# Last scattering summed by the matrix engine, buffers given back earlier, gelu moved to VectorE

**Trace summary.** One profiled execution on the slowest core, in us unless ns is written; L12 is line 12 of the kernel. 1 busy time (PEld: TensorE's weight loads), 2 busy tenths in 40 slices (PEclk: granted clock), 3 DMA queues, 4 the chain that ended last, 5 costly groups with the idle time before them and its releaser, 6 DMA issues.

```text
span 1706.7 us, 22589 instructions
## 1 busy us (share of the span) xinstructions
PE 1644.5 (96%) x8847; PEld 1393.6 (82%) x8847; DVE 1357.1 (80%) x1216; ACT 982.6 (58%) x858; POOL 322.0 (19%) x398
## 2 busy tenths in 40 slices
PE   8999999999999999999999999999999999999995
PEld 8787879999888787788788788788788888887884
DVE  4778774554587887688899888898888898888896
ACT  4124424443333443577677677777777776777773
POOL 7817510890423751000000000000000000000000
PEclk9999999999999999999999999999999999999998
DMA  9431366555444135599999899999999998999992
GB/s 286 141 124 56 124 224 204 189 177 188 125 136 149 56 124 219 202 377 374 334 372 367 299 379 377 340 369 337 334 377 349 352 374 319 361 378 335 376 370 79
DMA packets 224741, 454.63 MB, mean 266 GB/s; under 512 B 7322, under 2 KB 69836, under 8 KB 224636
## 3 DMA queue, kind: packets, MB, share of 16 engines
q1 hardware_dynamic: 223024, 448.33, 73.9%
q0 software_dynamic: 1504, 4.82, 1.0%
q10 hardware_dynamic: 108, 0.03, 0.0%
HBM read 452.09 MB, written 1.05 MB: 266 GB/s over the span
## 4 chain that ended last, share of the span: by engine, by line
PE 79%; DVE 13%; POOL 5%; ACT 2%; issue 1%; DMA 0%; POOLq 0%; DVEq 0%; SPq 0%; ACTq 0%
PE bank L1070 74%; DVE split L1672 3%; PE bank L1537 2%; ACT split L828 1%; DVE h_t L2050 1%; PE bank L1154 1%; PE bank L1513 1%; PE bank L1311 1%; PE bank L1301 1%; DVE lk L1742 1%; POOL stat L675 1%; DVE xr L1826 0%; DVE work L1785 0%; PE bank L1161 0%; DVE xi L1826 0%
## 5 line engine op out<-in xcount | busy, mean ns | idle before, releaser
L1672 DVE TENSOR_TENSOR split<-raw,split 128x2048 fp32r<-128x2048 f32 x336 | 768.3, 2292 | 109.7 <-ACT split L828 109.0
L828 ACT ACTIVATE split<-raw 128x2048 fp32r<-128x2048 f32 x336 | 645.4, 1923 | 198.8 <-PE bank L1070 198.8
L1070 PE MATMUL bank<-split,xe_h 128*128 128x512 f32 x1792 | 578.4, 394 | 11.4 <-DVE split L1672 10.1
L1070 PEld LDWEIGHTS bank<-split,xe_h 128*128 128x128 f32 x1792 | 337.1, 188 | 87.9 <-DVE split L1672 16.0
L1070 PE MATMUL bank<-split,xe_l 128*128 128x512 f32 x896 | 349.5, 390 | 0.0
L1070 PE MATMUL bank<-split,et_h 128*128 128x512 f32 x896 | 286.4, 390 | 0.0
L674 POOL TENSOR_SCALAR stat<-stat 128x1 f32<-128x1 f32 (+1 forms) x10 | 2.6, 260 | 1155.1 <-DVE stat L2078 1004.9
L1070 PEld LDWEIGHTS bank<-split,et_h 128*128 128x128 f32 x896 | 168.2, 188 | 34.7
L1070 PEld LDWEIGHTS bank<-split,xe_l 128*128 128x128 f32 x896 | 168.9, 188 | 33.2
L1070 PE MATMUL bank<-split,et_l 128*128 128x512 f32 x448 | 174.3, 389 | 0.0
L1664 DVE TENSOR_TENSOR split<-raw,split 128x2048 fp32r<-128x2048 f32 x33 | 78.4, 2379 | 82.1 <-ACT split L820 82.0
(11 more groups left out here) (416 smaller groups left out, 2378.2 us busy)
## 6 DMA issues: line engine op xcount, KB each, us to landing
raw<-in_moe_w_gate_dram SPq DMA_DIRECT2D x112, 1024.0 KB, 6.4
raw<-in_moe_w_up_dram SPq DMA_DIRECT2D x112, 1024.0 KB, 6.5
raw<-in_moe_w_down_dram SPq DMA_DIRECT2D x112, 1024.0 KB, 6.2
raw<-in_w_in_dram SPq DMA_DIRECT2D x36, 1024.0 KB, 5.2
raw<-in_ffn_w_gate_dram SPq DMA_DIRECT2D x11, 1024.0 KB, 5.5
raw<-in_ffn_w_up_dram SPq DMA_DIRECT2D x11, 1024.0 KB, 5.4
raw<-in_ffn_w_down_dram SPq DMA_DIRECT2D x11, 1024.0 KB, 5.2
raw<-in_w_o_dram SPq DMA_DIRECT2D x8, 1024.0 KB, 5.0
```

Source lines behind the costliest of these rows:

```text
L828: act.activation(whi[(N_SPLIT + j) % SPLIT], raw[s], ACT.Copy).then_inc(S("hi_full"), 1)
L1070: ins = pe.matmul(dst, lhs, rhs, start=start, stop=stop)
L1672: dve.tensor_tensor(wlo[m], raw[s], whi[m].bitcast(F32), ALU.subtract).then_inc(S("lo_full"), 1)
```

**Old kernel.**

| | us |
|---|---|
| median of 3 runs (lowest to highest) | 1709.21 (1706.1 to 1712.06) |
| the profiled execution, time | 1708.41 |
| the profiled execution, span | 1706.7 |
| PE busy / DVE busy / ACT busy / POOL busy | 1644.5 / 1357.1 / 982.6 / 322.0 |

**Computes.**

```python
def layer_norm(x, g, b):
    mu = jnp.mean(x, axis=-1, keepdims=True)
    var = jnp.mean(jnp.square(x - mu), axis=-1, keepdims=True)
    return (x - mu) * lax.rsqrt(var + LN_EPS) * g + b

def swiglu(x, wg, wu, wd):                     # float32 throughout
    return (jax.nn.silu(x @ wg) * (x @ wu)) @ wd

def moe_ffn(x, router, wg, wu, wd):            # x: 256 tokens x 1024; 8 experts, 1024 -> 3584 -> 1024
    top_val, top_idx = lax.top_k(x @ router, TOP_K)          # TOP_K = 2
    top_w = jax.nn.softmax(top_val, axis=-1)
    out = jnp.zeros((256, 1024))
    for e in range(N_EXPERTS):
        gate_e = jnp.sum(jnp.where(top_idx == e, top_w, 0.0), axis=-1)
        out = out + gate_e[:, None] * swiglu(x, wg[e], wu[e], wd[e])
    return out

for l in range(2):
    proj = h @ w_in[l]
    ...                                        # u, q, f, v, ... and the gates are slices of proj
    y = s5_scan(u, ...)                        # state space branch
    y = jax.nn.gelu(y)
    y = y * jax.nn.sigmoid(y @ w_glu + b_glu)
    ...                                        # hgrn2 branch, sparse attention branch
    g = jax.nn.sigmoid(gates).reshape(bsz, seq, 3, 1024)
    mixed = g[:, :, 0] * y_ssm + g[:, :, 1] * y_hg + g[:, :, 2] * y_att
    h = layer_norm(ALPHA * h + mixed @ w_o[l], ln_g[l, 0], ln_b[l, 0])
    ffn = swiglu(h, ...) if l == 0 else moe_ffn(h, ...)
    h = layer_norm(ALPHA * h + ffn, ln_g[l, 1], ln_b[l, 1])
return h
```

**Patch.**

- In the last expert PE first multiplies `h_t` by the identity into the four banks of the scattering, which is then added on top; DVE takes the statistics from the banks and ACT copies the sums back to `h_t`. The last normalised block is stored in two halves.
- `split_free` is told on the last matmul that reads a tile, or on the first matmul or transpose that follows, the gathering's included.
- At the end of an expert, the next one's split tiles g0 and g1 stand ahead of the gathered copies and of `y`, and its fourth tile stands ahead of DVE's four additions. The selections stand one group earlier, and DVE's wait for the scaled `h_t` stands behind the first expert. ACT loads the value for its branch ahead of the experts.
- The four gelu products move from POOL to DVE, the sigmoid one tile earlier on ACT; the last part of `mixed_l` stands ahead of a low part; the normalised queries stand later on DVE; x is waited for in two blocks; three of eight clock-keeping matmuls ahead of the experts go.

```diff
...
+        last_parts = ((0, 0, 1024), (1, 0, 512), (1, 512, 1024))
...
-                sp.dma_start(h_t[:, tb, :], x[0, tb * P:(tb + 1) * P, :]).then_inc(S("x_in"), 16)
+                sp.dma_start(h_t[:, tb, :], x[0, tb * P:(tb + 1) * P, :]).then_inc(S(("x0_in", "x1_in")[tb]), 16)
...
-            for tb in range(TB):
-                sp.wait_ge(S("h_ready"), 2 * (2 * DEPTH - 1) + tb + 1)
-                sp.dma_start(out[0, tb * P:(tb + 1) * P, :], h_t[:, tb, :]).then_inc(S("stored"), 16)
-            sp.wait_ge(S("stored"), 32)
+            for part, (tb, a, b) in enumerate(last_parts):
+                sp.wait_ge(S("out_ready"), part + 1)
+                sp.dma_start(out[0, tb * P:(tb + 1) * P, a:b], h_t[:, tb, a:b]).then_inc(S("stored"), 16)
...
-                taken(pool, "ssy", l)
-                link(pool.tensor_tensor(yg, ys, ys, ALU.mult))
-                link(pool.tensor_scalar(yg, yg, 0.044715, 1.0, ALU.mult, ALU.add))
-                pool.tensor_tensor(yg, yg, ys, ALU.mult).then_inc(S("gelu_in"), 1)
-                pool.wait_ge(S("gelu_sig"), L)
-                pool.tensor_tensor(yg, ys, ysig, ALU.mult).then_inc(S("gelu"), 1)
...
                 act.wait_ge(S("states"), 2 * (4 * l + 4))
                 high_part("wout", l, 2, 0)
+                act.wait_ge(S("gelu_in"), L)
+                act.activation(ysig, yg, ACT.Sigmoid, scale=2 * math.sqrt(2 / math.pi)).then_inc(S("gelu_sig"), 1)
                 high_part("wout", l, 2, 1)
                 gate(10)
                 high_part("wout", l, 0)
-                act.wait_ge(S("gelu_in"), L)
-                act.activation(ysig, yg, ACT.Sigmoid, scale=2 * math.sqrt(2 / math.pi)).then_inc(S("gelu_sig"), 1)
...
+                if not x.last:
+                    hi_e(x, "g", 0, 0, ahead=1)
                 if x.gathers:
                     gathered(x)
                 if not x.last:
-                    hi_e(x, "g", 0, 0, ahead=1)
+                    hi_e(x, "g", 0, 1, ahead=1)
                 act.wait_ge(S("gslot"), x.times(1, 1))
                 for i in range(2):
                     act.activation(y_h[:, 512 * i:512 * i + 512], x.full(act, "y", i)[:, :], ACT.Copy,
                                    scale=gslot[:, 0:1]).then_inc(S("y_h"), 1)
                 if not x.last:
-                    hi_e(x, "g", 0, 1, ahead=1), hi_e(x, "u", 0, 0, ahead=1)
-
+                    hi_e(x, "u", 0, 0, ahead=1)
+
+            act.wait_ge(S("over_ready"), 1)
+            most = act.value_load(over_i[0:1, 0:1], min_val=0, max_val=T)
             run_pass(act, 0, pass_start, expert)
-            act.wait_ge(S("over_ready"), 1)
-            with act.If(act.value_load(over_i[0:1, 0:1], min_val=0, max_val=T) > CAP):
+            lasts = [Expert(second, NE // 2 - 1, 1, last=True) for second in range(2)]
+            with act.If(most > CAP):
+                for q in range(4):
+                    tb, hf = divmod(q, 2)
+                    act.activation(h_t[:, tb, 512 * hf:512 * hf + 512], lasts[0].full(act, "sc", q)[:, :], ACT.Copy
+                                   ).then_inc(S("h_sum"), 1)
                 run_pass(act, 1, pass_start, expert)
+                for q in range(4):
+                    lasts[1].full(act, "sc", q)
+            for q in range(4):
+                tb, hf = divmod(q, 2)
+                act.wait_ge(S("last_stats"), q + 1)
+                act.activation(h_t[:, tb, 512 * hf:512 * hf + 512], lasts[0].full(act, "sc", q)[:, :], ACT.Copy
+                               ).then_inc(S("h_final"), 1)
 
 
...
+                        pe.wait_ge(S(("x0_in", "x1_in")[tb]), 16)
...
-                    keep_clock(4, "rank")
+                    keep_clock(2, "rank")
...
                     for k in range(2):
                         for tb in range(TB):
-                            ins = pe.matmul(b[:, 2 * CAP * k:2 * CAP * (k + 1)], src[:, tb, P * (kk + k):P * (kk + k + 1)],
-                                            sel[:, tb, :], start=tb == 0, stop=tb == TB - 1)
+                            ins = mm(b[:, 2 * CAP * k:2 * CAP * (k + 1)], src[:, tb, P * (kk + k):P * (kk + k + 1)],
+                                     sel[:, tb, :], tb == 0, tb == TB - 1)
                     done_e(x, ins, "xe", i)
+
+            def rel(ins):
+                if owed:
+                    ins.then_inc(S("split_free"), 1)
+                    owed.clear()
+                return ins
 
             def up_half(x, kind, g, half, b, ahead=0):
                 wh, wl = (w.rearrange("p (k n) -> p k n", k=4) for w in halves(x, kind, g, half, ahead))
...
+                if half == 0:
+                    ins.then_inc(S("split_free"), 1)
+                else:
+                    owed.append(1)
                 return ins
 
             def up_e(x, kind, g):
...
                     ins = pe.transpose(b[:, P * f:P * f + CAP], ea[g % 2][:, P * f:P * f + P], ident)
+                    if f == 0:
+                        rel(ins)
                 done_e(x, ins, "t", g)
 
...
-                    owed.append(1)
+                    if g == GR_MOE - 1 and half == 1:
+                        owed.append(1)
+                    else:
+                        ins.then_inc(S("split_free"), 1)
                     if g == GR_MOE - 2 and half == 0:
                         turned_e(x, g + 1)
 
...
                 pe.wait_ge(bank_free[b], n)
                 up_half(x, "g", 0, 0, bank[b])
-                assert owed
+                assert not owed
...
 
+                if x.last:
+                    for q in range(4):
+                        tb, hf = divmod(q, 2)
+                        mm(room_e(x, "sc", q)[:, :], ident, h_t[:, tb, 512 * hf:512 * hf + 512], True, False)
                 x.taken(pe, "y", 0), x.taken(pe, "y", 1)
                 for q in range(4):
                     tb, hf = divmod(q, 2)
                     b = room_e(x, "sc", q)
                     cs = slice(512 * hf, 512 * hf + 512)
-                    pe.matmul(b[:, :], selT[:, tb, :], y_h[:, cs], start=True, stop=False)
+                    mm(b[:, :], selT[:, tb, :], y_h[:, cs], not x.last, False)
                     done_e(x, pe.matmul(b[:, :], selT[:, tb, :], y_l[:, cs], start=False, stop=True), "sc", q)
...
-                dve.wait_ge(S("rms"), L)
-                dve.wait_ge(S("kid"), L)
-                cqb, kvb = by(256)(full(dve, "cq", l)), by(256)(full(dve, "kvi", l))
-                for tb in range(TB):
...
+                dve.wait_ge(S("rms"), L)
+                dve.wait_ge(S("kid"), L)
+                cqb, kvb = by(256)(full(dve, "cq", l)), by(256)(full(dve, "kvi", l))
+                for tb in range(TB):
...
                 ins.then_inc(bank_free[plan[("ssy", l)][0]], 1)
-                for name in (("gate", l, 11), ("wout", l, 2, 0), ("wout", l, 2, 1), ("wout", l, 0), ("wo", l, 0)):
+                taken(dve, "ssy", l)
+                low_part("gate", l, 11)
+                link(dve.tensor_tensor(yg, ys, ys, ALU.mult))
+                link(dve.tensor_scalar(yg, yg, 0.044715, 1.0, ALU.mult, ALU.add))
+                dve.tensor_tensor(yg, yg, ys, ALU.mult).then_inc(S("gelu_in"), 1)
+                low_part("wout", l, 2, 0)
+                dve.wait_ge(S("gelu_sig"), L)
+                dve.tensor_tensor(yg, ys, ysig, ALU.mult).then_inc(S("gelu"), 1)
+                for name in (("wout", l, 2, 1), ("wout", l, 0), ("wo", l, 0)):
                     low_part(*name)
                 dve.wait_ge(S("gelu"), L)
...
                 all_branches(3), mixed_rest(2)
+                mixed_rest(3)
                 low_part("wo", l, 2)
-                mixed_rest(3)
                 low_part("wo", l, 3)
...
+                lo_e(x, "u", 0, 1)
+
+            def scattered(x):
+                for q in range(4):
+                    tb, hf = divmod(q, 2)
+                    hs = h_t[:, tb, 512 * hf:512 * hf + 512]
+                    done_e(x, dve.tensor_tensor(hs, hs, x.full(dve, "sc", q)[:, :], ALU.add), "sc", q)
 
             def expert(x):
...
-                lo_e(x, "u", 0, 1)
+                order = Link(dve, "dve_loop", start=x.pair * SEL_LINKS + x.second * (NE // 2 * SEL_LINKS))
                 for g in range(GR_MOE):
                     more = g + 1 < GR_MOE
...
-                    if x.half == 1 and g in (2, 3):
-                        select_expert(order, g - 2)
-                    if x.half == 1 and g in (4, 5):
-                        select_places(order, g - 4)
+                    if x.half == 1 and g in (1, 2):
+                        select_expert(order, g - 1)
+                    if x.half == 1 and g in (3, 4):
+                        select_places(order, g - 3)
+                if not x.last:
+                    lo_e(x, "g", 0, 0, ahead=1)
                 if x.gathers:
...
                 if not x.last:
-                    lo_e(x, "g", 0, 0, ahead=1)
+                    lo_e(x, "g", 0, 1, ahead=1)
                 for i in range(2):
```

(71 more changed lines are left out.)

**Estimate beforehand.** The prediction took PE to bound nearly all of the kernel, busy 1644.5 of 1706.7 us. Its terms, 6 + 2.5 + 4.5 + 3 = 16 us, became 15 off 1709: 1694 us, 1685 to 1703 in 8 of 10 cases.

**Effect.** Change in run time: -1.5%.

| | before | changed |
|---|---|---|
| median of 4 runs, us (lowest to highest) | 1708.34 (1706.1 to 1712.06) | 1683.0 (1681.87 to 1685.05) |
| ratio, 95% interval | | 0.9851 [0.983, 0.9872] |
| the profiled execution's span, us | 1706.7 | 1680.1 |
| PE busy, us | 1644.5 | 1639.5 |
| PE standing still (span less busy), us | 62.2 | 40.6 |

The changed kernel is faster by 25.3 us; the prediction was 1694 with a range of 1685 to 1703. The two profiled executions differ by 26.6 us: PE stands still 21.6 us less, and is busy 5.0 us less, with 8849 matmul records instead of 8847.

What follows compares the result with a forecast made beforehand.

Steps and rivals of the forecast that it cites:

- PE bounds the kernel, so only its standing still can be given back: Whole kernel: PE is busy 1644.5 of 1706.7 us, so the change can give back only parts of 62 us standing still.
- Layers: Glu and mixing, two layers: about 1.5 us each for gelu off POOL and for the last mixed part moved; 6 us.
- Experts' start: Start of the experts: DVE no longer waits 4.10 us for POOL's scaling; about 2.5 us go, part left to copies.
- Experts' ends: An expert's end: fourth split ahead of DVE's additions mostly removes PE's wait; 1.1 us in each of four pairs, 4.5 us.
- Gatherings: Three gatherings: no gain expected, as the split set ahead of the copies holds up PE's last gathering matmuls.
- The end: Kernel's end: branch comes while PE scatters, identity's four matmuls fit in PE's wait for y; 3 us with smaller store.
- The clock: Experts' start: with three clock-keeping matmuls fewer, PE's clock falls, already 0.91 in that stretch; part of the slower case.
- The way to the slower side: Clock falls at the experts' start and gatherings lose 2 us each, eating the gains: about 1716 us; chance of slower 0.03.

**Why the prediction was right in direction and too small.**

The measured outcome is 25.3 us (1708.34 to 1683.0 us) where 15 were predicted, so 1683.0 lies below the range of 1685 to 1703. Its main cause is that PE stands still less: 40.6 us instead of 62.2 in the profiled executions, because the split tiles, gelu and the statistics reach it, or the end, without a stop. No single part gives half of it. The other 5.0 us are busy time of PE, much of it by TensorE's clock, which is worth 3.2 us net between the two profiles.

- **"PE bounds the kernel, so only its standing still can be given back."** Right for 21.6 of 26.6 us of span.
- **Layers: 3 us each, 1.5 for gelu and 1.5 for what stood ahead of the last mixed part.** Right in mechanism. With gelu back on POOL the glu and mixing stage became 2.0 us longer in each layer, with the mixed part back 1.36 us: 3.4 us a layer. Gelu was put too low for a reason that was overlooked: the prediction charged DVE with the four products, which take 0.68, 0.43, 0.69 and 0.69 us there, but POOL's products had stretched DVE's low parts beside them from 2.28 to 3.13, 2.71 and 3.38 us. That is 2.4 us of 2.5 given back.
- **Experts' start: 2.5 us for not waiting for POOL's scaling.** This step failed. From the norm's root ahead of the experts to their second stretch of 72 matmuls it took 43.15 us before and 39.48 in the changed kernel, but 40.81 with the wait put back and 40.68 to 40.87 in four kernels without the wait in which only other parts were put back. So the wait was worth nothing in those executions, as PE's gathering matmuls ran at a lower clock (granted 0.63 to 0.66 over 8 us, 0.82 in the changed kernel's profile) and ended as late; 1.3 us is the most that a run shows for it. The rest of the 3.7 us came with the wait in place too: 1.4 are clock in the first matmuls of the experts, and 0.9 lie ahead of them, where the clock-keeping matmuls ahead of the ranking went; that last share was not tested by itself.
- **Experts' ends: 1.1 us in each of four pairs by the fourth split ahead of the additions.** Right in mechanism, low in size: with the old order put back each of these ends took 1.43 us more, 5.7 us in all. What was not seen is on what this hangs: with the new order but buffers told free late, the kernel took 1699.07 us, which loses 17 of the 25 us. Early freeing alone, with the old order, left these ends at 38.07 us as before.
- **Gatherings: nothing.** Right in the order's part: PE stops 1.66 us before the last four gathering matmuls, as DVE makes a split ahead of its copies, and the order loses 0.45 us there, net. Wrong in the sum, since the selections had been left out: their earlier place gives 0.6 us in each second expert of a pair, 2.4 us in four.
- **The end: 3 us, as the branch comes while PE scatters, the identity for nothing.** The size was right (3.2 us and 0.4 for the store), the reason half wrong. With the additions on DVE behind the branch, 1.4 us of it came; the identity with ACT's copies gave the other 1.8, as DVE has four instructions instead of eight. Nor did the identity fit in PE's wait for y: it took 3.60 us, from 1663.39 to 1666.99, while y's low part was there at 1665.13.
- **Left out: the normalised queries' place on DVE.** Before, PE stood 1.7 us for `hR` near 47 us, behind POOL's chain, and its long stretch of 364 matmuls began at 60.11 us; in the changed kernel's profile it begins at 57.46. That is 2.65 us, and it lasts: with buffers told free late the kernel began the stretch at 57.46 us as well, had the full clock in layer 0's scan, and ended that scan 2.66 us earlier than the kernel before. In other executions PE's first matmuls are slower; there the place gives 0.6 us or nothing.
- **The clock.** The prediction named it as the way to the slower side, since matmuls that keep it were taken away. In the profiles it went both ways. The clock of 0.72 behind the wait for gelu, 0.72 in the first expert matmuls and 0.87 in the scan of layer 1 became 1.00, for 4.4 us; in the scan of layer 0 it fell from 1.00 to 0.78, which took back 1.2. None of this is shown to come from the change. A rerun with gelu on POOL had the same stop of 1.7 us at full clock in layer 0, and so had layer 1 of the kernel before. The scan of layer 1 took the longer 37.6 us again in two of six kernels with its code unchanged, and 36.3 in the other four. The full clock over that part of layer 0's scan came back in four of the six.
- **The way to the slower side: 1716 us, from a clock that falls at the experts' start and 2 us lost at each gathering.** The gatherings would have been 6 us of the 22 between 1694 and 1716; the rest was not worked out. The order lost 0.45 us at a gathering.

Summed by the profiles: 8.4 us in the two layers' mixing stages (1.7 of it clock), 1.4 at the beginning (2.65 for the queries less 1.2 of clock), 1.3 in the scan of layer 1 (clock), 3.7 at the experts' start (1.4 of it clock), 5.7 at four ends, 1.2 at three gatherings, 0.8 in the last group, 3.6 at the end. That is 26.1 of 26.6 us, where the prediction's sum was 16. The step that failed most is the sum's list of places, which put at nothing what it did not name: gatherings and last group, the queries and the clock make 7.8 of the 10.1 us that it lacks (2.0, 2.65 and 3.2), the sizes of the named places the rest. How much of this another pair of executions would show stays open: the queries' 2.65 us and the clock's 3.2 us differ between profiles of the same code.

**What to carry to other kernels.**

When PE is busy for 96% of the time, ask the trace for PE's waits alone and price every row of it that the diff can touch: moves of tiny instructions (a selection of 0.6 us, a normalisation ahead of a chain) gave here 2.4 and up to 2.7 us. An early release can be worth nothing with the old order of instructions and 17 us with the new one, so look for the buffer on which the reordered instruction will wait. Before pricing a part by one run with it put back, compare the same stretch in all runs that share its code: here a stretch of 40 us differed by 1.3 us with the clock alone, as much as the wait that was to be priced. When work leaves POOL for DVE, compare DVE's other instructions with and without POOL beside them before charging DVE.

**What the hardware showed beyond expectation.**

- DVE's 128x2048 subtraction of two SBUF tiles took 2.28 us by itself and 2.71 to 3.38 beside POOL's products on 128x512. The Trainium skill, page "SBUF — State Buffer", section "Who interferes with whom", says that a VectorE instruction with two SBUF inputs contends with a GpSimd one that reads SBUF; the trace agrees. In the records this shows as a longer instruction.
- A stop of 1.7 us ahead of the glu matmuls in layer 0 was followed by a granted clock of 0.72 over 6 us in the kernel before and by 1.00 in the kernel with gelu back on POOL. The Trainium skill, page "TensorE: Matmul & The Clock Gate", section "Part 1: The HAM clock gate", describes the lower of the two levels as the default that activity releases, with the moment varying from run to run; the trace agrees with the variation.
- Between 10 and 16 us PE ran 28 matmuls in the profile of the changed kernel and 17, 17, 22 and 22 in those of four others with the same code up to there, busy throughout and with a granted clock of 1.00 in the records. What slowed them is open.
